# Eight ranks of a second head pair lend their expert rows too

### What does this kernel compute?

```python
def peer_ffn(h, peer_wq, peer_keys, peer_u, peer_v):
    ...
        q = (xc @ peer_wq).reshape(n_tok, PEER_HEADS, 2, PEER_HALF)
        s = jnp.einsum('thpc,pnc->thpn', q, peer_keys).astype(jnp.float32)
        s_top, i_top = lax.top_k(s, PEER_TOPK)
        cand = s_top[..., 0, :, None] + s_top[..., 1, None, :]
        cand_idx = i_top[..., 0, :, None] * N_KEYS + i_top[..., 1, None, :]
        best, pos = lax.top_k(cand.reshape(n_tok, PEER_HEADS, PEER_TOPK * PEER_TOPK), PEER_TOPK)
        experts = jnp.take_along_axis(
            cand_idx.reshape(n_tok, PEER_HEADS, PEER_TOPK * PEER_TOPK), pos, axis=-1)
        g = jax.nn.softmax(best, axis=-1).astype(xc.dtype)
        u = peer_u[experts]
        v = peer_v[experts]
        a = jax.nn.gelu(jnp.einsum('thkd,td->thk', u, xc), approximate=False) * g
        return jnp.einsum('thk,thkd->td', a, v)
```

### What does the change do?

The first 8 ranks of head pair 2 become lenders as well, so there are 24 lender slots, two of every three from slot 25 to 59. Their experts are spread to all partitions behind the first 2048, with a gap of 128 places that holds the asks of head pair 0 and then -1. The searches of head pairs 2 and 3 go over all lent experts. The one-hot rows, gate sums and their banks grow from 16 to 24 ranks. ScalarE makes the lent GELU one plain slot earlier, before that slot's weights. A gain row is loaded and spread by one product instead of 16. The list ADD_SLOTS is empty.

```diff
@@ -107,35 +107,45 @@
 SQUARES_AT = [1, 2, 4, 5]
 X_PART = [-(-(k + 1) * KEYS // CHUNK) - 1 for k in range(KC)]
 ALONE = 8
-LENDER = 1
+LENDER, MORE = 1, 2
+MORE_RANKS = 8
 LENT = TOPK * P
+ASIDE = P
+MORE_AT = LENT + ASIDE
+TAIL = MORE_AT + MORE_RANKS * P
+RANKS = TOPK + MORE_RANKS
 EXPERTS = NK * NK
 ASKS = {1: 0, 0: TOPK, 2: TOPK + 8, 3: 2 * TOPK + 8}
 NASK = 3 * TOPK + 8
-EARLY_PAIRS = 0
-PAIRS = EARLY_PAIRS + TOPK // 2
-PAIR_AT = [28 + 4 * (n // 2) + n % 2 for n in range(2 * PAIRS)]
-LEND_AT = PAIR_AT[2 * EARLY_PAIRS:]
-_own = iter([(hg, k) for hg in (0, 2, 3) for k in range(TOPK)])
-PLAN = [(LENDER, LEND_AT.index(s)) if s in LEND_AT else next(_own) for s in range(SLOTS)]
+LENT_ASK = {0: LENT, 2: TAIL, 3: TAIL + TOPK}
+LENT_W = TAIL + 2 * TOPK
+PAIRS = RANKS // 2
+PAIR_AT = [25 + 3 * (n // 2) + n % 2 for n in range(RANKS)]
+_own = iter([(hg, k) for hg in (0, 2, 3) for k in range(MORE_RANKS if hg == MORE else 0, TOPK)])
+_lent = iter([(LENDER, k) for k in range(TOPK)] + [(MORE, k) for k in range(MORE_RANKS)])
+PLAN = [next(_lent) if s in PAIR_AT else next(_own) for s in range(SLOTS)]
 IDX_MADE = [0, 2, LENDER, 3]
...
+FREE_ORDER = []
 for _s in range(SLOTS):
     if _s not in PAIR_AT:
-        SUM_ORDER.append(_s)
+        FREE_ORDER.append(_s)
     if _s in PAIR_AT[3::2] or _s == PAIR_AT[-1] + 2:
         _b = PAIR_AT.index(_s) // 2 - 1 if _s in PAIR_AT else PAIRS - 1
-        SUM_ORDER += PAIR_AT[2 * _b:2 * _b + 2]
-DOT_SLOTS = [_s for _s in range(SLOTS) if _s not in PAIR_AT]
-SUM_AT = [SUM_ORDER.index(_s) for _s in range(SLOTS)]
+        FREE_ORDER += PAIR_AT[2 * _b:2 * _b + 2]
+SUM_ORDER = [_s for _s in FREE_ORDER if _s not in ADD_SLOTS]
+SUM_AT = {_s: SUM_ORDER.index(_s) for _s in SUM_ORDER}
 PIECES = 5
-FINAL_ROWS, BORROW_2, ROUTE_3, FRONT_ROWS, LEND, ASK, HOT_ROWS, LATE_ROWS = 2, 3, 6, 7, 10, 11, 14, PAIR_AT[-1] + 3
+FINAL_ROWS, BORROW_2, ROUTE_3, FRONT_ROWS, LEND, ASK, HOT_ROWS, LATE_ROWS = 2, 3, 6, 7, 10, 11, 14, SLOTS - 3
...
 HOT_AT = [14, 15, 18, 22]
-HOT_SUMS = [15, 18, 22, 26]
+HOT_SUMS = [15, 18, 22, 24]
+HOT_BANKS, HOT_W = (0, 1, 3), 6
...
-        place = sb("place", [P, TOPK], U32)
+        place = sb("place", [P, RANKS], U32)
...
+        sels = [sb(f"sel{b}", [P, 2, TOPK]) for b in range(3)]
...
         sb = Region(START_END)
         extra = [sb(f"extra{b}", [P, CHUNK]) for b in range(EXTRA)]
-        hot_r = sb("hot_r", [P, PARTS, TOPK, OWN], BF16)
+        ranks = sb("ranks", [P, RANKS, OWN], BF16)
+        hot_row = sb("hot_row", [P, RANKS, OWN], BF16)
...
+        sb = Region(u_t_at)
+        hot_r = sb("hot_r", [P, PARTS, RANKS, OWN], BF16)
...
+        lent_g = Region(scale_row_at)("lent_g", [P, RANKS, OWN])
...
-            g.iota(place[:, :], pattern=[[P, TOPK]], base=0, channel_multiplier=1).then_inc(pool_made, 1)
+            g.iota(place[:, 0:TOPK], pattern=[[P, TOPK]], base=0, channel_multiplier=1).then_inc(pool_made, 1)
+            g.iota(place[:, TOPK:], pattern=[[P, MORE_RANKS]], base=MORE_AT, channel_multiplier=1).then_inc(pool_made, 1)
...
-            pool.wait_ge(y_tok_ready, 1)
+            pool.wait_ge(x_mid_ready, 1)
             g.tensor_copy(silu_gate[:, :, :], silu[:, :, 0:1].to_broadcast([P, KC, OWN])).then_inc(silu_gate_ready, 1)
-            g.tensor_tensor(gcol_diag[:, :, :], ident[:, :].unsqueeze(1).to_broadcast([P, KC, P]),
-                            colv("g_ffn_post").unsqueeze(2).to_broadcast([P, KC, P]), ALU.mult).then_inc(gdiag_ready, 1)
...
             gate_e(LENDER)
             copy_q(3)
             copy_scores(3)
+            act.wait_ge(ids_turned, 2)
+            f(ids_t[:, :], ps[0:2 * TOPK, 2, 0:P], ACT.Copy).then_inc(ids_t_ready, 1)
+            act.wait_ge(lent_spread, 3)
+            f(lent[:, MORE_AT:TAIL], banks2(0, D), ACT.Copy).then_inc(lent_ready, 1)
             gate_e(2)
...
                 if s in PAIR_AT:
                     copy_u(PAIR_AT.index(s))
                 else:
+                    if s - 2 in PAIR_AT[::2]:
+                        lent_gelu(PAIR_AT.index(s - 2) // 2)
                     expert_weight(s)
-                    if s - 3 in PAIR_AT[::2]:
-                        lent_gelu(PAIR_AT.index(s - 3) // 2)
...
-                x = LENT + ASKS[hg]
-                ins = v.scalar_tensor_tensor(out=lent[:, x:x + ranks], in0=sel[:, 0, at], scalar=float(NK),
-                                             in1=sel[:, 1, at], op0=ALU.mult, op1=ALU.add)
                 if hg == LENDER:
+                    ids = lent_own[:, :]
+                else:
+                    ids = lent[:, LENT_ASK[hg]:LENT_ASK[hg] + ranks]
+                ins = v.scalar_tensor_tensor(out=ids, in0=sel[:, 0, at], scalar=float(NK), in1=sel[:, 1, at],
+                                             op0=ALU.mult, op1=ALU.add)
+                if hg in (LENDER, MORE):
                     ins.then_inc(lender_ids, 1)
-                    dve.wait_ge(lender_ids, 1)
+                    dve.wait_ge(lender_ids, 1 if hg == LENDER else 2)
                 else:
                     step.link(ins)
...
             def search(hg, n):
 
-                dve.wait_ge(lent_ready, 2)
+                dve.wait_ge(lent_ready, 3 if hg in (2, 3) else 2)
                 x = ASKS[hg]
-                for at in range(x, x + n, 8):
-                    step.add(v.max_index(found[:, at:at + 8], lent[:, LENT + at:LENT + at + 8], lent[:, 0:LENT + at + 8]))
+                for at in range(0, n, 8):
+                    if hg == LENDER:
+                        ids, seen = lent_own[:, at:at + 8], LENT
+                    else:
+                        ids, seen = lent[:, LENT_ASK[hg] + at:LENT_ASK[hg] + at + 8], LENT_ASK[hg] + at + 8
+                    step.add(v.max_index(found[:, x + at:x + at + 8], ids, lent[:, 0:seen]))
                 step.sync()
-                return slice(x, x + n), lent[:, LENT + x:LENT + x + n]
+                return x
+
+            def skip(hg, k, x, n, ids):
+
+                cols = slice(hg * TOPK + k, hg * TOPK + k + n)
+                return v.scalar_tensor_tensor(out=idx[:, cols], in0=is_lent[:, x:x + n], scalar=float(EXPERTS), in1=ids,
+                                              op0=ALU.mult, op1=ALU.add)
+
+            def borrowed(hg, k, x, n):
+
+                at, last = slice(x, x + n), LENT if hg == 0 else TAIL
+                step.add(v.tensor_scalar(not_lent[:, at], found[:, at], float(last), None, ALU.is_ge))
+                step.link(v.tensor_scalar(is_lent[:, at], found[:, at], float(last), None, ALU.is_lt))
+                y = LENT_ASK[hg] + x - ASKS[hg]
+                skip(hg, k, x, n, lent[:, y:y + n]).then_inc(idx_ready, 1)
+
+            def repeated(hg, n, ids, at):
+
+                x = ASKS[hg]
+                dve.wait_ge(pool_made, 5)
+                step.link(v.tensor_tensor(is_lent[:, x:x + n], found[:, x:x + n], place[:, at:at + n], ALU.not_equal))
+                return skip(hg, 0, x, n, ids)
 
             def borrow(hg, n):
 
-                at, ids = search(hg, n)
-                step.add(v.tensor_scalar(not_lent[:, at], found[:, at], float(LENT), None, ALU.is_ge))
-                step.link(v.tensor_scalar(is_lent[:, at], found[:, at], float(LENT), None, ALU.is_lt))
-                cols = slice((hg + 1) * TOPK - n, (hg + 1) * TOPK)
-                v.scalar_tensor_tensor(out=idx[:, cols], in0=is_lent[:, at], scalar=float(EXPERTS), in1=ids,
-                                       op0=ALU.mult, op1=ALU.add).then_inc(idx_ready, 1)
+                x = search(hg, n)
+                borrowed(hg, TOPK - n, x, n)
+                if hg == 0:
+                    dve.wait_ge(idx_ready, 2)
+                    step.link(v.memset(lent[:, LENT:LENT + n], -1.0))
 
             def lend():
 
-                dve.wait_ge(pool_made, 4)
-                at, ids = search(LENDER, TOPK)
-                step.link(v.tensor_tensor(is_lent[:, at], found[:, at], place[:, :], ALU.not_equal))
-                v.scalar_tensor_tensor(out=idx[:, LENDER * TOPK:(LENDER + 1) * TOPK], in0=is_lent[:, at], scalar=float(EXPERTS),
-                                       in1=ids, op0=ALU.mult, op1=ALU.add).then_inc(idx_ready, 1)
+                search(LENDER, TOPK)
+                repeated(LENDER, TOPK, lent_own[:, :], 0).then_inc(idx_ready, 1)
+
+            def lend_more():
+
+                x = search(MORE, TOPK)
+                step.link(repeated(MORE, MORE_RANKS, lent[:, TAIL:TAIL + MORE_RANKS], TOPK))
+                borrowed(MORE, MORE_RANKS, x + MORE_RANKS, TOPK - MORE_RANKS)
 
             def keep_own(hg, n):
 
                 x = ASKS[hg]
-                own = slice(TOPK - n, TOPK)
                 gate_norm(hg)
-                dve.wait_ge(pool_made, 4)
-                step.link(v.tensor_copy(asks[:, 2, x:x + n], gate[:, hg, own]))
+                dve.wait_ge(pool_made, 5)
+                step.link(v.tensor_copy(asks[:, 2, x:x + n], gate[:, hg, TOPK - n:TOPK]))
                 if hg == LENDER:
```

(156 more changed lines are left out.)

2 lines of the change are left out of this document (1 added, 1 removed).

### Where does the old version spend its time?

One profiled execution on the slowest core, in us unless ns is written; L12 is line 12 of the kernel. 1 busy time (PEld: TensorE's weight loads), 2 busy tenths in 40 slices (PEclk: granted clock), 3 DMA queues, 4 the chain that ended last, 5 costly groups with the idle time before them and its releaser, 6 DMA issues.

```text
span 372.7 us, 5455 instructions; the slowest of 8 cores (366.9 to 372.7 us)
## 1 busy us (share of the span) xinstructions
PE 278.0 (75%) x2051; PEld 171.9 (46%) x2051; DVE 216.5 (58%) x473; ACT 112.7 (30%) x284; POOL 110.3 (30%) x100
## 2 busy tenths in 40 slices
PE   2978988738879968397388566179978977667776
PEld 1565667425445755375256311033425644343434
DVE  1231459882465149936989999989982212122245
ACT  3130413302223012103044163033546433333423
POOL 1000000791001129202603643243773644342000
PEclk9996989968998999869959966765999999998999
DMA  7999999999999999999998999999999999999992
GB/s 199 320 327 337 339 348 346 343 343 339 316 330 287 311 335 342 345 336 325 310 312 281 317 315 347 334 347 358 282 343 334 339 334 340 339 345 332 320 345 99
DMA packets 18162, 119.65 MB, mean 321 GB/s; under 512 B 2954, under 2 KB 3338, under 8 KB 4062
## 3 DMA queue, kind: packets, MB, share of 16 engines
q0 software_dynamic: 9744, 61.82, 49.5%
q1 hardware_dynamic: 8208, 57.28, 45.9%
q10 hardware_dynamic: 184, 0.20, 0.3%
HBM read 126.42 MB, written 0.26 MB: 340 GB/s over the span
## 4 chain that ended last, share of the span: by engine, by line
DVE 32%; PE 28%; DMA 27%; issue 5%; ACT 3%; another core or an unknown queue 2%; SPq 1%; POOL 0%; DVEq 0%; POOLq 0%
DMA ring<-in_experts,idx 21%; DVE ring L1201 7%; DMA ring<-in_ada_mix 7%; PE ps L1408 4%; DVE found L1123 4%; PE ps L1340 4%; DVE ring L853 4%; PE ps L1396 2%; DVE extra L1201 2%; PE ps L1492 1%; PE ps L1294 1%; PE ps L1461 1%; DVE hot_p L1181 1%; PE ps L1619 1%
## 5 line engine op out<-in xcount | busy, mean ns | idle before, releaser
L604 POOL DMA_INDIRECT ring<-in_experts,idx x44 | 51.8, 1177 | 62.4 <-PE ps L1619 36.1
L1619 PE MATMUL ps<-ring,diag 128*64 128x512 f32 x148 | 44.1, 704 | 22.5 <-ACT diag L785 22.5
L1201 DVE SCALAR_TENSOR_TENSOR ring<-ring,hf_tok 128x1024 f32<-128x1024 f32 x37 | 45.3, 1224 | 23.5 <-DMA ring<-in_experts,idx 21.1
L853 DVE SCALAR_TENSOR_TENSOR ring<-ring,silu_row 128x1024 f32<-128x1024 f32 x24 | 33.8, 1455 | 0.0
L1619 PEld LDWEIGHTS ps<-ring,diag 128*64 128x64 f32 x148 | 9.8, 154 | 48.6 <-ACT diag L785 42.5
L780 ACT ACTIVATE gel<-dot 128x1 f32<-128x1 f32 x48 | 9.7, 201 | 62.8 <-DVE ring L1201 44.3
L768 ACT ACTIVATE u_t<-ps 128x1024 f32<-128x1024 f32 x16 | 16.2, 1024 | 21.7 <-PE ps L1677 21.6
L1340 PE MATMUL ps<-w_kva,x_t 128*128 128x192 f32 x96 | 20.8, 375 | 2.0 <-DVE w_kva L872 2.0
L1619 PE MATMUL ps<-extra,diag 128*64 128x512 f32 x44 | 14.9, 782 | 8.5 <-ACT diag L785 8.1
L1340 PEld LDWEIGHTS ps<-w_kva,x_t 128*128 128x128 f32 x96 | 18.7, 221 | 4.8 <-issue 3.5
L1218 DVE TENSOR_TENSOR pair_diag<-ps,lent_g 128x128 f32<-128x128 f32 x8 | 2.3, 292 | 31.8 <-PE ps L1692 24.4
(11 more groups left out here) (307 smaller groups left out, 507.9 us busy)
## 6 DMA issues: line engine op xcount, KB each, us to landing
ring<-in_ada_rows SPq DMA_DIRECT2D x12, 1024.0 KB, 26.0
ring<-in_ada_mix SPq DMA_DIRECT2D x8, 1024.0 KB, 25.4
ring<-in_w_gate SPq DMA_DIRECT2D x8, 1024.0 KB, 28.3
ring<-in_wq SPq DMA_DIRECT2D x8, 1024.0 KB, 19.1
ring<-in_w_poolx SPq DMA_DIRECT2D x4, 1024.0 KB, 14.1
ring<-in_w_out SPq DMA_DIRECT2D x4, 1024.0 KB, 10.7
x_t<-in_x_t SPq DMA_DIRECT2D x3, 1024.0 KB, 20.3
ring<-in_uqk SPq DMA_DIRECT2D x2, 1024.0 KB, 31.1
```

What stands on the lines that cost most here:

```text
L604: g.indirect_dma_start(out=spot(s)[:, :], out_offset=None, in_=a["experts"], in_offset=at, bounds_check=EXPERTS - 1, oob_is_err=False).the ...
L853: ins = v.scalar_tensor_tensor(out=rows[:, n, :], in0=rows[:, n, :], scalar=1.0, in1=silu_row[:, :], op0=ALU.mult, op1=ALU.mult, accum_out ...
L1201: v.scalar_tensor_tensor(out=u, in0=u, scalar=1.0, in1=hf_tok[:, :], op0=ALU.mult, op1=ALU.mult, accum_out=dot[:, s:s + 1]).then_inc(dot_r ...
L1619: ins = mm(ps[half * OWN:(half + 1) * OWN, 2, :], weights, rows[:, half * D // 2:(half + 1) * D // 2], start=(s == SUM_ORDER[0]), stop=(s ...
```

### How fast was the old version?

| | |
|---|---|
| time, median of 3 (lowest to highest) | 373.79 us (373.29 to 375.76) |
| the profiled execution's own time | 374.45 us |
| its span, slowest core (all cores) | 372.7 us (366.9 to 372.7) |
| busy share PE / DVE / ACT / POOL | 75% / 58% / 30% / 30% |
| DMA | 119.65 MB, mean 321 GB/s |

### Did it help?

The edit cost 9.2% of the run time.

The changed kernel took 410.46 us (median of 4, 406.59 to 412.92) against 373.54 us for the kernel before beside it: a ratio of 1.092, with a 95% interval of 1.081 to 1.103. It is 37 us slower. On a second chip it took 409.85 us against 378.22. The profiled execution took 409.46 us. Its slowest core is core 0 (407.4 us), and that of before was core 2. Where a median of an experiment includes executions in which one half of the chip was disturbed, the lowest time stands beside it.

What follows compares the result with a forecast made beforehand. The prediction took fetching expert rows to bound the kernel from 180 us to near its end. About 6 us saved less about 4 us lost gave -2 us: 371.5 us, range 366.5 to 377.0.

Steps and rivals of the forecast that it cites:

- The rows saved: Software fetch queue: another 1024 lent rows, looked through by three eighths of the askers, spare 1.8 to 2.3 MB, 5.3 to 6.8 us.
- The wait of TensorE: Lending stage: with a backlog TensorE waits 0.96 us and one activation more for ScalarE; period 7.9 us, about 4 us lost.
- the worst case: Strongest way to slower: all 12 periods run at 7.9 us from 275.7 us, and the kernel takes 376.5 us.
- The clock: TensorE's products priced from 170 run between 280 and 300 us, 7.7 us for four slots; no term for a lower clock.
- What lies behind the last pair: Kernel's end: last pair starts at 362.6 us; with its rows, four plain slots and the gate blocks, 376.5 us.
- Making it good: After the lending periods: TensorE's backlog drains late, so part of the saving, about 4 us, is lost.
- VectorE's lateness: Before lending: longer searches, gate sums and one-hot rows, less three plain dots, make VectorE some 4 to 5 us late.
- The queue as cover for VectorE: When lending begins: rows need at least 11.9 us from issue to landing, so the queue holds most of VectorE's lateness.

### Why was the prediction wrong?

The main cause of the slowdown is ScalarE's order: in each of the 12 periods of two lender slots and one plain slot, it makes the lent GELU before the plain slot's weights. The lent GELU can't begin until TensorE has ended the lent dots, and TensorE's next work in program order is the plain slot's rows, which need those weights. So TensorE waits for ScalarE every time, with nothing to do. With those two steps of ScalarE exchanged, and all 24 lender slots kept, the kernel took 380.46 us where the changed one took 409.85 on the same (second) chip: 29.4 of the 31.6 us lost there. The wait itself is less than half of that. On the two cores that kept a granted clock of 1.00 through the lending stage, the wrong order cost 13 us (386.5 and 385.6 us against 373.3 and 372.2), which is 12 periods of 1.1 us. On cores 0 to 3 it cost 28 to 34 us, since their clock fell to 0.83 to 0.91 for long stretches and the products took longer as well.

Point by point:

- **The rows saved: right.** 1.8 to 2.3 MB less were forecast. The queue of core 2 went from 61.82 to 59.72 MB, that of core 0 from 61.91 to 60.04.
- **The wait of TensorE: right at the full clock, the loss from it wrong.** The prediction gave a period 7.9 us, 6.6 of products and 1.3 of wait, and from that 4 us of loss, with 376.5 us as the worst case. Measured from the last plain rows ahead of the first pair to those after the last one, 276.55 to 392.16 us, 12 periods took 115.6 us on the slowest core, 9.6 each. Only the last two took the 7.87 us of the forecast (376.42, 384.29, 392.16). The wait came to 1.15 us in the periods with the fastest products and to 1.73 us in slower ones, 21.6 us in 13 waits.
- **The clock: left out of the sum.** The products were priced at the granted clock of 1.00 that the kernel before showed from 280 to 320 us on its profiled core. In the changed kernel the slowest core was granted 0.76 and 0.71 in the same windows (1.00 is 2.4 GHz), after a stretch at 0.55, near the level of 1.2 GHz, in which VectorE held it up. One period between two plain rows then took 11.0 us (294.45 to 305.49), where the kernel with the order turned round took 6.47 at 1.00. Both ways of taking the gaps away ended the swing of cores 0 to 3. With the order turned round all four stayed at 1.00 from 280 to 340 us. With eight useless products in each gap cores 2 and 3 stayed at 1.00 from 280 us and cores 0 and 1 from 340; the lowest time was then 400.70 us, as those products take 1.98 us each time in place of the wait of 1.15. With the gaps, none of the four stayed at 1.00 in either profiled execution. But the gaps alone are not enough: cores 4 and 5 had the same gaps on the second chip and kept 1.00. Why one half of the chip swings and the other does not stays open. The Trainium skill, in "TensorE: Matmul & The Clock Gate" (A second HAM failure mode: psum-queue depth-cycling), tells of a kernel whose clock swings between its levels because TensorE idles briefly between groups of products; the runs agree on cores 0 to 3, with 0.83 to 0.91 from 300 to 320 us with the gaps and 1.00 without, and disagree on cores 4 and 5, with 1.00 either way.
- **What lies behind the last pair: priced too low.** The worst case let the last period start at 362.6 us and the kernel end at 376.5, 13.9 us later. On core 5 of the second chip, at the forecast pace of 7.87 us, the last period started at 362.45 us and the span ended at 385.6, 23.2 us later: 7.9 us for the period and 15.3 for the last pair's rows, four plain slots and the gate blocks. So even where the clock held, the worst case was at least 9 us too low.
- **Making it good: the step that misled most.** The prediction let the backlog "drain late" within 4 us. In the kernel before with only the new pitch and order, 8 such periods of 8.2 to 11.4 us cost nothing measurable (ratio 1.004, 0.999 to 1.010): 13 plain slots came behind, in which VectorE takes a dot every 1.33 us. With 24 lender slots up to slot 59 four plain slots are left. So the wait seems to be paid less by the period than by what is behind: as long as TensorE catches up before the end, fetching hides it. This is argued and not shown by itself, for in the changed kernel the fetch queue had also run low before the pairs began, which is the next point.
- **VectorE's lateness: about right, in part by luck.** All searches took 4.6 us more (forecast 5) and the gate sums 1.8 (forecast 2). The last dot ahead of the first pair ended 3.2 us later (273.8 for 270.6 us, mean of the eight cores), where 4 to 5 were forecast. The 270.8 us that the prediction took for slot 27's dot is slot 24's on that core; slot 27's ended at 275.5. That its first pair began at 275.7, close to the measured 276.55, is luck.
- **The queue as cover for VectorE: wrong.** The forecast took the shortest landing, 11.9 us, as slack for 4 to 5 us of lateness. Seven us more of VectorE in the kernel before cost 4.5 us (2.9 to 6.1). A short landing says how much is in flight at one moment, while the buffers come free one by one behind VectorE. In the changed kernel fetching stopped besides for the ids: the first expert of head pair 3 moved up from slot 38 to slot 24, and the issuing engine stood 9.4 us until VectorE's longer search had them. The DMA engines were busy 0.47, 0.92, 0.74 and 0.97 of the four tens of us from 240 to 280, 9 us idle together on core 0, against 0.98, 0.97, 0.99 and 1.01 on the same core before. That is more than the rows saved bring in (2.1 MB at 337 GB/s, 6.2 us), and the kernel with the order turned round ended 2.2 us above the kernel before. How the 9 us divide between late ids and late dots was not tried.

These are the issues of that stretch in the changed kernel, from GpSimd's timeline:

```profile
230.91 0.99 POOL L622 DMA_INDIRECT ring<-in_experts,idx  x1 [0.30 <-issue]
241.31 0.99 POOL L622 DMA_INDIRECT ring<-in_experts,idx  x1 [9.41 <-DVE idx L1163]
246.83 1.43 POOL L622 DMA_INDIRECT ring<-in_experts,idx  x1 [4.53 <-PE ps L1683]
```

Between 230.91 and 246.83 us one fetch is issued, where a whole one takes 3.1 us to transfer (1.05 MB at 337 GB/s); the queue runs empty behind them. On the same core the kernel before issued four in that stretch.

### What carries over to other kernels?

Where an engine works strictly in order, ask of each helper that feeds it: does the helper's program put something in front that needs this engine's last result? Such a loop costs its full latency each round, and it is invisible as long as another resource is slower; so price it with what lies behind it to catch up. Price the products too at a lower granted clock than the kernel before shows: here 13 us of waits came with 15 to 20 us of slower products. And when a change saves bytes, look for the stretch in which the queue is fed latest, since that is where the saving is lost.

### What did the runs show of the hardware?

A granted clock of 0.81 stands in many rows and is neither of TensorE's two levels: from 280 to 320 us cores 4 to 7 of the changed kernel had 0.81 in both windows, and with the order turned round cores 6 and 7 had it while cores 0 to 5 had 1.00. In the kernel before cores 0 and 1 had it from 280 to 300 us, and cores 2 and 3 had 1.00. The Trainium skill, in "TensorE: Matmul & The Clock Gate" (Seeing it yourself), says that a current limit takes a whole die to 13/16 of the rate, 0.81, when three of its cores run dense products. The first of these runs agrees in value and extent; the other two agree in value only, as two cores of one die had it and two had not, and there the measurement decides. The two chips of the later runs gave the kernel before 382.46 and 378.22 us, against 373.54 on the first. By the lowest times (377.83, 375.76 and 371.75) some 6 us lie between chips: a difference of a few us is read beside its own runs of before only.
